# An encoder layer on eight cores: SSM projection pass by pass behind a constant tile, last LayerNorm on VectorE

## The chip, the cores and the metric

One Trainium2 chip; the kernel is one program on all 8 of its cores, which never talk to each other. The metric is device time in microseconds of the slowest core, as the median of several runs. A core has TensorE (matmuls into PSUM), VectorE, ScalarE, GpSimd, and DMA queues that are issued from SyncE (SP), ScalarE or GpSimd.

## The reference, cut to what matters

One layer of a hybrid encoder, 1024 tokens, width 1024. What the change touches is the projection `z = x @ w_in + b_in` (of its columns the SSM input `su` and the forget logits `ff`) and the last LayerNorm:

```python
z = x @ w_in + b_in
fq, fk, fv, ff, su, cq, ck, cv, g_fox, g_ssm, g_ca = jnp.split(z, np.cumsum(_SPLITS)[:-1], axis=-1)
...
x = _layer_norm(DN_ALPHA * x + h, ln_g[l, 2], ln_b[l, 2])     # h = conv FFN of x

def _layer_norm(x, g, b):
    mu = jnp.mean(x, axis=-1, keepdims=True)
    var = jnp.mean(jnp.square(x - mu), axis=-1, keepdims=True)
    return (x - mu) * lax.rsqrt(var + LN_EPS) * g + b
```

In between stand three token mixers with gates, a cross-attention into 256 memory tokens, and the gated MLP with a causal convolution; the change does not touch them.

## The kernel before, in words

Each core makes the output of its own 128 tokens. Since attention and the SSM look back, it also works on a window of NX = 1026 tokens that ends with its own. x comes in transposed, as KD = 8 tiles of 128 features x 1026 tokens (`XRAW`); the program's other inputs come as 87 weight slots of 1 MB and some small tensors.

Projections that feed keys, values and the SSM are made from split numbers: a float32 tensor is rounded to a shorter form (`XH`, `WH`, on ScalarE), the remainder is `XL`, `WL` (on VectorE), and a product is the sum of three matmuls: high x high, high x low, low x high.

**The head.** SP issues, for k = 0 to 7, the load of x tile k and of the 256 columns of weight slot 0 that belong to it (semaphore `xraw[k]`). ScalarE first places the forget-gate weights in `WF` (cleared before by GpSimd), then for each k rounds x (`x_hi`), then the weights (`w0_hi`), L1341 to L1344; at k = 0 it then waits for the SSM's rates, which it loaded itself. VectorE for each k subtracts for `XL` (`x_lo`), then `WL` (`w0_lo`), L1698 to L1704, with short chains of SSM set-up steps between the tiles. TensorE runs `pe_first` (L524): for each k the forget logits (four float32 matmuls over 256 tokens each, L531), and then, for each of the 7 blocks of 128 earlier tokens, the three split matmuls of 256 columns into that block's PSUM bank (L539): 21 matmuls per k, 168 in all. Behind them come two bias matmuls per block (`pe_su_bias`, L520), the core's own tokens (`pe_own`, L555), then the blocks of the other projections (`pe_block`, L572 and L580).

**The middle.** Every engine's order is written out by hand in the block of that engine; counting semaphores tie them. Loads go round a ring of weight buffers and are issued by SP when the stage that used the buffer is done.

**The tail.** The last stage, `pe_down` (L1083), makes four quarters of the row, 256 columns each. For each, VectorE adds the residual into `YT` (L1145) and takes `bn_stats` (L1148). After the last, `dve_rows` (L1150) aggregates mean and variance; ScalarE takes the square root (`act_rows`, L1167); VectorE makes 1/std with one Newton step and -mean/std (`stat(6)`); then each quarter goes ScalarE (`YT * 1/std - mean/std`, L1172), VectorE (times gain `GROW`, L1164), GpSimd (plus bias `BROW`, `pool_rows`, L1179), and SP stores it (L1216). `GROW` and `BROW` were loaded long before.

Of the kernel before, what the change touches and what calls it, by code (L numbers as in the profile page):

```python
# [18 lines left out]
F32 = mybir.dt.float32  # L19
F32R = mybir.dt.float32r  # L20
BF16 = mybir.dt.bfloat16
ALU = mybir.AluOpType
ACT = mybir.ActivationFunctionType
# [3 lines left out]
P = 128  # L27
D = 1024
# [126 lines left out]
OUTER = 7  # L155
# [95 lines left out]
def hybrid_layer(nc, xT, x_own, memT, w_slots, w_ff, b_ff, b_cols, su_bias, valid_u, valid_k, fox_halo_mask,  # L251
                 ca_mask, ca_halo_mask, halo_on, g_row, b_row, back_count, lam_re, lam_im, log_dt, b_re, b_im, c_re, c_im,
                 ssm_d, rel, rel_halo, conv, ln_cols, cum_scratch, out):
    with ExitStack() as ctx:
        sem = lambda name: ctx.enter_context(nc.semaphore(name))
# [27 lines left out]
        IDN, ONES = at("IDN", 184, P), at("ONES", 184.5, P)  # L283
# [53 lines left out]
        YT, XFT = at("YT", 149.5, D), at("XFT", 153.5, D)  # L337
        GROW, BROW = at("GROW", 157.5, D), at("BROW", 161.5, D)
# [5 lines left out]
        bank = lambda b: PS[:, b * HALF:(b + 1) * HALF]  # L344
# [4 lines left out]
        xh, xl = v3(XH, KD, NX), v3(XL, KD, NX)  # L349
# [20 lines left out]
        def raw_piece(q):  # L370
# [40 lines left out]
        lns = [{n: sem(f"ln{k}_{n}") for n in ("mean", "centred", "squared", "var", "veps", "sqrt", "rstd",  # L411
                                               "normed0", "normed", "scaled0",
                                               "scaled", "masked")} for k in range(2)]
        ln3 = {n: sem("ln3_" + n) for n in ("params", "turned", "copied", "stats", "step", "sqrt", "ready",
                                              "normed", "scaled", "shifted")}
        xa = {n: sem("xa_" + n) for n in ("s", "max", "nmax", "exp", "rsum", "p", "t", "copied",
                                          "halo_cols", "pv", "out")}
        conv_step, gelu_done = sem("conv_step"), sem("gelu_done")
# [104 lines left out]

        def pe_first(pe):  # L524

            pe.wait_ge(wff_ready, 1)
            for k in range(KD):
                pe.wait_ge(xraw[k], 32)
                for c in range(S // FFT):
                    x0 = k * NX + K0 + FFT * c  # L530
                    mm = pe.matmul(bank(6)[FFM * c:FFM * c + FFM, 0:FFT], wf[:, k, :], XRAW[:, x0:x0 + FFT],  # L531
                                   start=(k == 0), stop=(k == KD - 1))
                if k == KD - 1:
                    mm.then_inc(ff_done, 1)
                pe.wait_ge(x_lo, k + 1)
                pe.wait_ge(w0_lo, k + 1)
                for b in range(OUTER):
                    for x_, w_ in ((xh, wh), (xh, wl), (xl, wh)):
                        pe.matmul(bank(block_bank(b))[:, 0:256], x_[:, k, P * b:P * b + P], w0_slice(w_, k),  # L539
                                  start=(k == 0 and x_ is xh and w_ is wh), stop=False)  # L540
            pe.wait_ge(sub_hi, 2)
            pe.wait_ge(sub_lo, 1)
            for j in range(OUTER):
                pe_su_bias(pe, j)
# [605 lines left out]
        def dve_rows(dve, chain):  # L1150
            dve.wait_ge(ln3["stats"], 4)
            chain(dve.bn_aggr(STATS[:, 24:26], STATS[:, 0:24]))
            dve.tensor_scalar(stat(2), stat(1), LN_EPS, None, ALU.add).then_inc(ln3["step"], 1)
            dve.wait_ge(ln3["sqrt"], 1)
            chain(dve.reciprocal(stat(4), stat(3)))
            chain(dve.tensor_tensor(stat(5), stat(4), stat(4), ALU.mult))
            chain(dve.tensor_tensor(stat(5), stat(5), stat(2), ALU.mult))
            chain(dve.tensor_scalar(stat(5), stat(5), -0.5, 1.5, ALU.mult, ALU.add))
            chain(dve.tensor_tensor(stat(4), stat(4), stat(5), ALU.mult))
            dve.scalar_tensor_tensor(stat(6), stat(0), -1.0, stat(4), ALU.mult, ALU.mult).then_inc(ln3["ready"], 1)  # L1160
            dve.wait_ge(ln3["params"], 32)
            for j in range(4):
                dve.wait_ge(ln3["normed"], j + 1)
                dve.tensor_tensor(quarter(YT, j), quarter(YT, j), quarter(GROW, j), ALU.mult).then_inc(  # L1164
                    ln3["scaled"], 1)

        def act_rows(act):  # L1167
            act.wait_ge(ln3["step"], 1)
            act.activation(stat(3), stat(2), ACT.Sqrt).then_inc(ln3["sqrt"], 1)
            act.wait_ge(ln3["ready"], 1)  # L1170
            for j in range(4):
                act.activation(quarter(YT, j), quarter(YT, j), ACT.Identity, bias=stat(6),  # L1172
                               scale=stat(4)).then_inc(ln3["normed"], 1)

        def pool_rows(pool):
            pool.wait_ge(ln3["params"], 32)
            for j in range(4):
                pool.wait_ge(ln3["scaled"], j + 1)
                pool.tensor_tensor(quarter(YT, j), quarter(YT, j), quarter(BROW, j), ALU.add).then_inc(  # L1179
                    ln3["shifted"], 1)  # L1180

        block = ctx.enter_context(nc.Block())

# [1 line left out]
        @block.sync  # L1185
        def _(sp_):
            def load(n):
                if n < NA:
                    if n == RAW_A:
                        sp_.wait_ge(w0_lo, KD)  # L1190
                    elif n > RAW_A:
                        for h in range(2):
                            wait_lo(sp_, 2 * (n - RAW_A) + h)
                    if n in (RAW_A, RAW_A + 1):
                        sp_.wait_ge(blk_done, OWN0 + 2 * (n - RAW_A) + 2)
                elif HOME_GATE[n] >= 0:
                    sp_.wait_ge(pair_done, HOME_GATE[n] + 1)
                elif HOME[n] < RAW_A:
                    for h in range(2):
                        wait_lo(sp_, 2 * (NA - RAW_A + HOME[n]) + h)  # L1200
                elif HOME[n] < 4:
                    sp_.wait_ge(blk_done, last_block(NA - 2) + 1)
                else:
                    sp_.wait_ge(blk_done, N_BLOCKS)
                sp_.dma_start(RAWS[HOME[n]][:, :], w_slots[n]).then_inc(raw[HOME[n]], 16)

            for k in range(KD):
                sp_.dma_start(XRAW[:, k * NX:(k + 1) * NX], xT[k]).then_inc(xraw[k], 16)
                c0 = k * 256
                sp_.dma_start(RAWS[HOME[0]][:, c0:c0 + 256], w_slots[0][:, c0:c0 + 256]).then_inc(xraw[k], 16)  # L1210
            sp_.wait_ge(xraw[X_AHEAD], 32)
            for n in range(1, N_SLOTS):
                load(n)
            for j in range(4):
                sp_.wait_ge(ln3["shifted"], j + 1)
                sp_.dma_start(out[:, j * 256:(j + 1) * 256], quarter(YT, j)).then_inc(out_stored, 16)  # L1216
            sp_.wait_ge(out_stored, 64)


        @block.gpsimd  # L1220
        def _(pool):
            pool.memset(WF[:, :], 0.0).then_inc(wff_clear, 1)
            for rows_ in (VROWR, SUBH, SUBL):
                pool.memset(rows_[:, :].bitcast(F32), 0.0).then_inc(bias_clear, 1)
            pool.memset(IDN[:, :], 0.0)
            pool.memset(IDB[:, :], 0.0)
            pool.memset(CMB[:, :], 0.0)
            pool.memset(ONES[:, :], 1.0 / D)
            pool.memset(BP[:, :], 0.0)
            pool.memset(CT[:, :], 0.0).then_inc(pool_set, 1)  # L1230
            pool.wait_ge(pool_set, 1)
# [93 lines left out]
            for dst, src in ((GROW, g_row), (BROW, b_row)):  # L1325
                pool.dma_start(dst[:, :], src.partition_broadcast(P)).then_inc(ln3["params"], 16)
            pool_ln_end(pool, 1, rt, OWN)
            pool_rows(pool)


        @block.scalar
        def _(act):
# [7 lines left out]
            act.activation(wf[:, :, 0:8], v3(WFF, KD, 8), ACT.Copy).then_inc(wff_ready, 1)  # L1340
            for k in range(KD):  # L1341
                act.wait_ge(xraw[k], 32)
                act.activation(xh[:, k, :], XRAW[:, k * NX:(k + 1) * NX], ACT.Copy).then_inc(x_hi, 1)
                act.activation(w0_slice(wh, k), w0_slice(raw_piece, k), ACT.Copy).then_inc(w0_hi, 1)  # L1344
                if k == 0:
                    act.wait_ge(rates, 48)
                    act.activation(spv(4), spv(2), ACT.Exp).then_inc(sa, 1)
                elif k == 1:
                    act.wait_ge(su, EXP_STEP)
                    act.activation(spv(6), spv(5), ACT.Exp).then_inc(sa, 1)  # L1350
                    act.activation(spv(23), spv(5), ACT.Exp, scale=float(P)).then_inc(sa, 1)
                elif k == 4:
                    act.wait_ge(su, SIN_STEP)
                    act.activation(spv(11), spv(9), ACT.Sin)
                    act.activation(spv(12), spv(10), ACT.Sin).then_inc(sa, 1)
# [269 lines left out]
        def _(dve):  # L1625
# [70 lines left out]
                unit(E(0, m), E(1, m))  # L1696

            for k in range(KD):  # L1698
                dve.wait_ge(x_hi, k + 1)
                TT(xl[:, k, :], XRAW[:, k * NX:(k + 1) * NX], xh[:, k, :].bitcast(F32),  # L1700
                   ALU.subtract).then_inc(x_lo, 1)
                dve.wait_ge(w0_hi, k + 1)
                TT(w0_slice(wl, k), w0_slice(raw_piece, k), w0_slice(wh, k).bitcast(F32),
                   ALU.subtract).then_inc(w0_lo, 1)  # L1704
                if k == 0:
                    rates_in()
                elif k == 2:
                    angles()
                elif k == 3:
                    half_angles()  # L1710
                elif k == 5:
                    first_step()
                elif k == 6:
                    doubled(1)
# [349 lines left out]
```

## Time and profile before

| | |
|---|---|
| median of 3 runs | 636.85 us (636.71 to 637.59) |
| the profiled execution | 636.35 us |
| its span, slowest core | 634.5 us; all cores 630.3 to 634.5 |
| TensorE matmuls | 597.2 us busy, 94% of the span |
| VectorE / ScalarE / GpSimd | 52% / 32% / 15% |
| HBM read | 107.23 MB, 170 GB/s over the span |
| granted TensorE clock, mean | 0.983 on the slowest core |

The span runs from the first to the last instruction of a core; the execution's time holds a little more, before and behind it. A row of the timeline tells when an instruction or a merged run of them began and how long it took; the durations of neighbours overlap, so the pitch (start to start) tells what one costs in a run. Where a row is marked with a bracket, it says how long the engine had been idle and what ended that.

### The profile page before, as it was taken

What the parts mean: (1) busy time and instruction counts of PE and PEld (TensorE: products, weight loads), DVE (VectorE), ACT (ScalarE), POOL (GpSimd) and SP (SyncE); (2) the same over time, 40 slices, a digit from 0 to 9 for tenths busy, and PEclk for the clock granted to TensorE, in tenths of its full rate; (3) what the DMA queues carried; (4) which work ended last, traced back from release to release, by engine and by line L of the source; (5) the groups of instructions that cost most, each with busy time, mean ns of one, the idle gap of its engine ahead of it and who ended that gap; (6) DMA issues with size and microseconds to landing.
All of it is one profiled execution on the core that took longest, in us unless ns stands there. A gap on an engine that the chain in (4) does not pass through costs nothing.

```text
span 634.5 us, 11842 instructions; the slowest of 8 cores (630.3 to 634.5 us)
## 1 busy us (share of the span) xinstructions
PE 597.2 (94%) x4939; PEld 559.2 (88%) x4939; DVE 328.4 (52%) x875; ACT 203.0 (32%) x405; POOL 95.2 (15%) x164
## 2 busy tenths in 40 slices
PE   4999999999999999999998998999999599999992
PEld 3899887899999999988897898999989599999992
DVE  2799982547675861234615555332430424446882
ACT  3727223202122212343534441413333121114651
POOL 3300000000243656022222310000101100000002
PEclk9999999999999999999998998999999989999997
DMA  8723222020223242999977848996669849999100
GB/s 222 223 64 76 68 67 66 1 68 2 67 68 99 71 114 94 264 318 316 306 267 206 235 141 258 339 327 205 203 195 260 270 127 260 300 288 297 59 1 33
DMA packets 19610, 108.56 MB, mean 171 GB/s; under 512 B 3346, under 2 KB 4914, under 8 KB 8420
## 3 DMA queue, kind: packets, MB, share of 16 engines
q1 hardware_dynamic: 15408, 97.01, 49.8%
q0 software_dynamic: 3568, 10.73, 6.6%
q8 instruction: 39, 0.64, 0.4%
q10 hardware_dynamic: 580, 0.06, 0.1%
q14 instruction: 15, 0.12, 0.1%
HBM read 107.23 MB, written 0.56 MB: 170 GB/s over the span
## 4 chain that ended last, share of the span: by engine, by line
PE 90%; DVE 6%; ACT 2%; DMA 1%; issue 1%; POOL 0%; POOLq 0%; SPq 0%; DVEq 0%
PE PS L512 31%; PE PS L572 16%; PE PS L580 12%; PE PS L1587 8%; PE PS L1099 5%; PE PS L539 4%; PE PS L767 2%; PE PS L781 2%; DVE SB L893 1%; PE PS L614 1%; PE PS L829 1%; PE PS L555 1%; DMA RAW<-in_w_slots 1%; DVE SB L875 1%; PE PS L651 1%; PE PS L664 1%
## 5 line engine op out<-in xcount | busy, mean ns | idle before, releaser
L512 PE MATMUL PS<-XF,RAW 128*128 128x130 f32 x832 | 96.2, 279 | 6.0 <-DVE XF L983 6.0
L512 PEld LDWEIGHTS PS<-XF,RAW 128*128 128x128 f32 x832 | 95.8, 194 | 6.3 <-issue 6.3
L572 PE MATMUL PS<-WH,XH 128*128 128x256 f32 x280 | 80.3, 287 | 0.0
L572 PE MATMUL PS<-WL,XH 128*128 128x256 f32 x280 | 78.6, 281 | 0.0
L572 PE MATMUL PS<-WH,XL 128*128 128x256 f32 x280 | 78.6, 281 | 0.0
L512 PE MATMUL PS<-XRES,RAW 128*128 128x130 f32 x512 | 61.6, 280 | 0.0
L512 PEld LDWEIGHTS PS<-XRES,RAW 128*128 128x128 f32 x512 | 59.9, 195 | 1.2 <-issue 1.0
L572 PEld LDWEIGHTS PS<-WH,XH 128*128 128x128 f32 x280 | 52.7, 188 | 2.3 <-ACT VC L593 0.4
L572 PEld LDWEIGHTS PS<-WL,XH 128*128 128x128 f32 x280 | 52.8, 188 | 0.0
L572 PEld LDWEIGHTS PS<-WH,XL 128*128 128x128 f32 x280 | 52.7, 188 | 0.0
L580 PE MATMUL PS<-XH,WH 128*128 128x512 f32 (+1 forms) x128 | 46.6, 364 | 0.0
L580 PE MATMUL PS<-XH,WL 128*128 128x512 f32 (+1 forms) x128 | 46.0, 360 | 0.0
L580 PE MATMUL PS<-XL,WH 128*128 128x512 f32 (+1 forms) x128 | 46.0, 359 | 0.0
L875 DVE CUSTOM_DVE_ANT_0 SB<-PS,MB 128x1024 f32<-128x1024 f32 (+1 forms) x16 | 16.4, 1025 | 36.4 <-PE PS L767 20.0
L492 DVE TENSOR_TENSOR WKL<-RAW,WKH 128x1024 fp32r<-128x1024 f32 x16 | 18.9, 1220 | 21.2 <-ACT WKH L485 21.2
L1484 ACT ACTIVATE GL<-CV 128x128 f32<-128x128 f32 x22 | 6.8, 310 | 65.6 <-DVE CV L1948 65.6
L580 PEld LDWEIGHTS PS<-XH,WH 128*128 128x128 f32 x128 | 24.1, 188 | 3.3
L580 PEld LDWEIGHTS PS<-XH,WL 128*128 128x128 f32 x128 | 24.1, 188 | 2.8
L580 PEld LDWEIGHTS PS<-XL,WH 128*128 128x128 f32 x128 | 24.1, 188 | 2.7
L715 POOL TENSOR_TENSOR YG<-T 128x130 f32<-128x130 f32 x16 | 7.7, 480 | 125.4 <-DVE T L680 125.3
L1946 DVE TENSOR_SCALAR CV<-PS,CONV 128x128 f32<-128x128 f32 x22 | 9.0, 409 | 32.5 <-PE PS L512 32.5
L1137 DVE TENSOR_TENSOR WDL<-RAW,WDH 128x1024 fp32r<-128x1024 f32 (+1 forms) x24 | 25.7, 1127 | 0.0
(364 smaller groups left out, 1291.4 us busy)
## 6 DMA issues: line engine op xcount, KB each, us to landing
RAW<-in_w_slots SPq DMA_DIRECT2D x87, 1024.0 KB, 7.4
XRAW<-in_xT SPq DMA_DIRECT2D x8, 513.0 KB, 8.6
MB<-cum_scratch POOLq DMA_DIRECT2D x8, 512.0 KB, 17.0
MB<-in_rel POOLq DMA_DIRECT2D x8, 320.0 KB, 9.2
RAW<-in_w_slots SPq DMA_DIRECT2D x8, 128.0 KB, 11.7
MRAW<-in_memT POOLq DMA_DIRECT2D x1, 1024.0 KB, 19.6
XRES<-in_x_own POOLq DMA_DIRECT2D x1, 520.0 KB, 6.0
GROW<-in_g_row POOLq DMA_DIRECT2D x1, 512.0 KB, 9.2
```

The lines of the kernel that those rows point to most:

```text
L492: dve.tensor_tensor(WKL[HOME[n]][:, c], RAWS[HOME[n]][:, c], WKH[i % 2][:, c].bitcast(F32), ALU.subtract).then_inc(mem_lo, 1)
L512: mm = pe.matmul(dst[:, f, :], w[:, c0:c0 + P], x[:, k, :], start=(k == 0), stop=(k == nk - 1))
L539: pe.matmul(bank(block_bank(b))[:, 0:256], x_[:, k, P * b:P * b + P], w0_slice(w_, k), start=(k == 0 and x_ is xh and w_ is wh), stop=False)
L572: mm = pe.matmul(dst[:, 0:256], x_[:, k, p0:p0 + P], w_(q)[:, w], start=(k == 0 and x_ is xh and w_ is wh), stop=(k == KD - 1 and x_ is xl ...
L580: mm = pe.matmul(dst[:, 0:n], w_(q)[:, w], x_[:, k, p0:p0 + n], start=(k == 0 and i == 0), stop=(k == KD - 1 and i == 2))
L767: mm = pe.matmul(PS[:, c0:c0 + w], q[r, p, HALO:OWN], keys[r, p, k0 + c:k0 + c + w], start=True, stop=(kind != "fox" or not last))
L781: mm = pe.transpose(turn_bank(u, g)[:, i * P:(i + 1) * P], src[:, col:col + P], IDN[:, :])
L875: dve.tensor_tensor_reduce(prob_tile(u)[:, 0:n], PS[:, c0:c0 + n], bias, 1.0, LOWEST, ALU.add, ALU.max, MX[:, b:b + 1]).then_inc(s_sum, 1)
L1099: mm = pe.matmul(dst, hp_tile(x, k), w, start=(k == 0 and i == 0), stop=(k == FF_TILES - 1 and i == 2))
L1137: dve.tensor_tensor(WDL[HOME[q // 2]][:, c0:c0 + w], raw_piece(q)[:, 0:w], WDH[d % WD_RING][:, 0:w].bitcast(F32), ALU.subtract).then_inc(w ...
L1587: mm = pe.matmul(dst[:, f, :], a, b, start=(k == 0 and t == 0), stop=(k == KD - 1 and t == 2))
L1946: ins = TS(cv, x_, tap(2), tap(3), ALU.mult, ALU.add)
```

## The change

In the head, TensorE first runs twelve matmuls of the constant tile `ONES` on itself, into bank 7, as soon as GpSimd has cleared `WF` (the clearing of `ONES` is moved ahead of it). For each k, ScalarE rounds the weights before x, VectorE subtracts for the weights before x, and TensorE goes through the 7 blocks once for each of the three products instead of making all three for a block; each pass waits for its own operand. In the tail, the four ScalarE and the four GpSimd steps go. VectorE makes `(YT - mean) * GROW` for each quarter before it waits for the square root, and `YT * (1/std) + BROW` after it; the stores wait for that.

```diff
         def pe_first(pe):
+            pe.wait_ge(wff_clear, 1)
+            for _ in range(12):
+                pe.matmul(bank(7)[:, 0:P], ONES[:, :], ONES[:, :], start=True, stop=True)
             pe.wait_ge(wff_ready, 1)
...
-                pe.wait_ge(x_lo, k + 1)
-                pe.wait_ge(w0_lo, k + 1)
-                for b in range(OUTER):
-                    for x_, w_ in ((xh, wh), (xh, wl), (xl, wh)):
+                for x_, w_, done in ((xh, wh, x_hi), (xh, wl, w0_lo), (xl, wh, x_lo)):
+                    pe.wait_ge(done, k + 1)
+                    for b in range(OUTER):
                         pe.matmul(bank(block_bank(b))[:, 0:256], x_[:, k, P * b:P * b + P], w0_slice(w_, k),
                                   start=(k == 0 and x_ is xh and w_ is wh), stop=False)
...
             dve.tensor_scalar(stat(2), stat(1), LN_EPS, None, ALU.add).then_inc(ln3["step"], 1)
+            dve.wait_ge(ln3["params"], 32)
+            for j in range(4):
+                dve.scalar_tensor_tensor(quarter(YT, j), quarter(YT, j), stat(0), quarter(GROW, j), ALU.subtract,
+                                         ALU.mult).then_inc(ln3["scaled"], 1)
             dve.wait_ge(ln3["sqrt"], 1)
...
             chain(dve.tensor_tensor(stat(4), stat(4), stat(5), ALU.mult))
-            dve.scalar_tensor_tensor(stat(6), stat(0), -1.0, stat(4), ALU.mult, ALU.mult).then_inc(ln3["ready"], 1)
-            dve.wait_ge(ln3["params"], 32)
             for j in range(4):
-                dve.wait_ge(ln3["normed"], j + 1)
-                dve.tensor_tensor(quarter(YT, j), quarter(YT, j), quarter(GROW, j), ALU.mult).then_inc(
-                    ln3["scaled"], 1)
+                dve.wait_ge(ln3["scaled"], j + 1)
+                dve.scalar_tensor_tensor(quarter(YT, j), quarter(YT, j), stat(4), quarter(BROW, j), ALU.mult,
+                                         ALU.add).then_inc(ln3["shifted"], 1)
...
-            act.wait_ge(ln3["ready"], 1)
-            for j in range(4):
-                act.activation(quarter(YT, j), quarter(YT, j), ACT.Identity, bias=stat(6),
-                               scale=stat(4)).then_inc(ln3["normed"], 1)
-
-        def pool_rows(pool):
-            pool.wait_ge(ln3["params"], 32)
-            for j in range(4):
-                pool.wait_ge(ln3["scaled"], j + 1)
-                pool.tensor_tensor(quarter(YT, j), quarter(YT, j), quarter(BROW, j), ALU.add).then_inc(
-                    ln3["shifted"], 1)
...
+            pool.memset(ONES[:, :], 1.0 / D)
             pool.memset(WF[:, :], 0.0).then_inc(wff_clear, 1)
...
-            pool.memset(ONES[:, :], 1.0 / D)
...
                 act.wait_ge(xraw[k], 32)
+                act.activation(w0_slice(wh, k), w0_slice(raw_piece, k), ACT.Copy).then_inc(w0_hi, 1)
                 act.activation(xh[:, k, :], XRAW[:, k * NX:(k + 1) * NX], ACT.Copy).then_inc(x_hi, 1)
-                act.activation(w0_slice(wh, k), w0_slice(raw_piece, k), ACT.Copy).then_inc(w0_hi, 1)
...
             for k in range(KD):
+                dve.wait_ge(w0_hi, k + 1)
+                TT(w0_slice(wl, k), w0_slice(raw_piece, k), w0_slice(wh, k).bitcast(F32),
+                   ALU.subtract).then_inc(w0_lo, 1)
                 dve.wait_ge(x_hi, k + 1)
                 TT(xl[:, k, :], XRAW[:, k * NX:(k + 1) * NX], xh[:, k, :].bitcast(F32),
                    ALU.subtract).then_inc(x_lo, 1)
-                dve.wait_ge(w0_hi, k + 1)
-                TT(w0_slice(wl, k), w0_slice(raw_piece, k), w0_slice(wh, k).bitcast(F32),
-                   ALU.subtract).then_inc(w0_lo, 1)
```

## Rows read from the trace of the kernel before

**Rows 1.** List of cores (span, granted clock), and the page's chain by engine

```profile
core 0: 634.5 us, clock 0.983
...
PE 90%; DVE 6%; ACT 2%; DMA 1%; issue 1%; POOL 0%; POOLq 0%; SPq 0%; DVEq 0%
```

**Rows 2.** Timeline of core 0, head: start us, us, engine line op out<-in

```profile
0.74 0.31 POOL L1222 MEMSET WF<- 128x256 f32 x1 [0.29 <-POOLq L2056]
...
7.47 1.06 ACT L1343 ACTIVATE XH<-XRAW 128x1026 fp32r<-128x1026 f32 x1 [2.35 <-DMA RAW<-in_w_slots]
...
8.44 0.40 ACT L1344 ACTIVATE WH<-RAW 128x256 fp32r<-128x256 f32 x1
8.57 1.23 DVE L1700 TENSOR_TENSOR XL<-XRAW,XH 128x1026 fp32r<-128x1026 f32 x1 [8.57 <-ACT XH L1343]
...
11.74 0.22 ACT L1347 ACTIVATE SP<-SP 128x16 f32<-128x16 f32 x1 [2.91 <-DMA SP<-in_log_dt]
...
20.34 1.06 ACT L1343 ACTIVATE XH<-XRAW 128x1026 fp32r<-128x1026 f32 x1 [2.73 <-DMA RAW<-in_w_slots]
```

**Rows 3.** Chain that ended last, core 0, head: start us, us, what

```profile
10.28 4.82 PE PS L539 x21
...
19.09 2.68 PE PS L539 x21
...
38.03 1.67 PE PS L520 x14
```

**Rows 4.** The same chain on core 4 (three rows), then on core 3

```profile
9.96 4.82 PE PS L539 x21
14.79 1.01 PE PS L531 x8
...
18.46 0.57 PE PS L531 x8
...
8.32 4.22 PE PS L539 x21
```

**Rows 5.** L555 and L1099, core 0 then 3: ns min/median/max, first and last start

```profile
L555 PE MATMUL PS<-XRAW,RAW x64: 273/275/276, 39.5 to 46.6; 128*128 128x130 f32 x64
...
L555 PE MATMUL PS<-XRAW,RAW x64: 272/275/276, 36.9 to 43.9; 128*128 128x130 f32 x64
...
L1099 PE MATMUL PS<-WDH,HPH x88: 280/283/365, 590.8 to 622.2; 128*128 128x256 f32 x88
...
L1099 PE MATMUL PS<-WDH,HPH x88: 280/283/365, 586.6 to 618.0; 128*128 128x256 f32 x88
```

**Rows 6.** Timeline of core 0, VectorE's second split and its first user

```profile
61.73 2.34 DVE L438 TENSOR_TENSOR WL<-RAW,WH 128x1024 fp32r<-128x1024 f32 x2
...
69.10 0.48 PE L580 MATMUL PS<-XH,WH 128*128 128x512 f32 x1
```

**Rows 7.** Timeline of core 0, two VectorE steps that don't wait for each other

```profile
51.65 0.42 DVE L1752 TENSOR_TENSOR BTMP<-BRAW,SP 128x256 f32<-128x256 f32 x1
51.99 0.42 DVE L1753 TENSOR_TENSOR BBAR<-BRAW,SP 128x256 f32<-128x256 f32 x1
```

**Rows 8.** Timeline of core 0, tail; then instructions on YT (as rows 5), and landing

```profile
624.00 0.15 DVE L1153 TENSOR_SCALAR STATS<-STATS 128x1 f32<-128x1 f32 x1
...
624.42 0.16 DVE L1155 RECIPROCAL STATS<-STATS 128x1 f32<-128x1 f32 x1 [0.27 <-ACT STATS L1169]
...
625.39 0.16 DVE L1160 SCALAR_TENSOR_TENSOR STATS<-STATS 128x1 f32<-128x1 f32 x1
...
626.86 3.26 POOL L1179 TENSOR_TENSOR YT<-YT,BROW 128x256 f32<-128x256 f32 x4 [119.41 <-DVE YT L1164]
...
L1164 DVE TENSOR_TENSOR YT<-YT,GROW x4: 424/611/939, 626.3 to 627.9; 128x256 f32<-128x256 f32 x4
L1216 SPq DMA_DIRECT2D out_dram<-YT x4: 332/338/347, 627.7 to 630.1; - x4
...
DMA to landing us min/median/max: 1.8/1.8/1.9
```

More of the change, by code:

```diff
@@ L413, in hybrid_layer @@
                                                "scaled", "masked")} for k in range(2)]
-        ln3 = {n: sem("ln3_" + n) for n in ("params", "turned", "copied", "stats", "step", "sqrt", "ready",
-                                              "normed", "scaled", "shifted")}
+        ln3 = {n: sem("ln3_" + n) for n in ("params", "turned", "copied", "stats", "step", "sqrt",
+                                              "scaled", "shifted")}
         xa = {n: sem("xa_" + n) for n in ("s", "max", "nmax", "exp", "rsum", "p", "t", "copied",
@@ L1327, in _ @@
             pool_ln_end(pool, 1, rt, OWN)
-            pool_rows(pool)
         @block.scalar
```

## The prediction

> **What bounds the kernel now.** I read the list of cores first, then the shares of the chain that ended last, then the chain and the timeline at the two ends that the change touches. The slowest core spans 634.5 us, and TensorE holds 90% of its chain [rows 1]. So engines other than TensorE matter only where TensorE waits for them: before its first long run, and after its last matmul.
>
> The head: x tile 0 and its weights land at 7.47 on core 0; ScalarE rounds x, then the weights (0.40); VectorE subtracts x (1.23) and then the weights; only then, at 10.28, do the 21 matmuls of k=0 begin [rows 2, 3]. They take 4.82 us, 0.23 each. Those of k=2 take 2.68, 0.128 each [rows 3]. For 256 columns 0.23 us is about 1.2 GHz and 0.128 about 2.4 GHz, each with a little for the start. The mean granted clock of 0.983 [rows 1] does not say where the slow stretches lie; I go by the time of one matmul. Core 4 is slow for all 21 and for the 8 matmuls behind them too (1.01 against 0.57 at full speed); core 3 needs 4.22 for the 21, which at 0.1 us saved by each fast one makes six fast ones [rows 4]. So an unbroken run turned fast after 3.3 us (core 3) to 5.8 us (core 4).
>
> The tail: from the variance (624.00) VectorE and ScalarE work in turn; then each quarter of the row goes ScalarE, VectorE, GpSimd, store. GpSimd is the slowest of the three, 3.26 us for four, and ends at 630.12 [rows 8]. The store behind it takes 0.34 to issue and 1.8 to land [rows 8].
>
> **Part 1, the passes.** Rounding the weights first puts 0.40 us before x: x is rounded at 7.47 + 0.40 + 1.06 = 8.93 [rows 2], and the first pass (seven matmuls of rounded x with rounded weights) needs nothing else, so it starts at about 9.05 and not 10.28: 1.2 earlier. The second pass needs the weights' remainder, VectorE's first step now, ready at about 8.3 (0.42 [rows 7] behind the rounding). The third needs that of x: 8.95 + 1.23 = 10.18; at full speed two passes of 7 x 0.128 end at 10.8, at half speed at 12. Neither wait holds anything up; behind each stands only the pass that needs it. Matmuls and weight loads are as many as before.
>
> **Part 2, the constant tile.** The 12 matmuls start when WF is cleared. The clearing of ONES now comes ahead of it; it has half as many columns, so costs less than WF's 0.31, and the start is at 1.4 at the latest instead of 1.05 [rows 2]. Behind this new wait on TensorE stand only the forget-gate matmuls. A float32 matmul of this width is two records of about 0.113 us (64 records from 39.5 to 46.6) [rows 5]; 24 of them take 2.7 us at full speed, 5.4 at half, so they end by 6.8. Core 0's data comes at 7.47, so they hide completely. On core 3, whose data comes about 2 us earlier, they may hold the forget-gate matmuls up by about one us; core 3 is 4 us ahead of the slowest, and this costs nothing. What they buy: 5.4 us lies inside the 3.3 to 5.8 us after which the runs of before turned fast, so most cores turn, perhaps not all. Whether a core keeps the clock over the gaps that follow (6.8 to 7.6, 8.2 to 9.0) the trace of before can't tell.
>
> Held clock, core 0: k=0 ends at 9.05 + 2.7 = 11.75. Then a wait that was not there: x tile 1. ScalarE is stuck behind the rates until 11.74 [rows 2], and then needs 0.22 + 0.40 + 1.06, to 13.4. Passes of k=1 run from 13.5 to 16.2, the forget-gate matmuls 0.57 more [rows 4], and k=2 starts at 16.75 against 19.09 [rows 3]: 2.3 earlier. From there TensorE is again the slower party: x tile 4, which lands late (20.34 [rows 2]), is rounded at 21.8, and TensorE wants it two steps of 3.25 on, at 23.25. Clock not held: 1.2 earlier if the fast stretch also begins earlier by this much, 0.6 if it begins at the old moment; I take 0.9. The slowest of eight cores decides, and the cores' clocks turn at different moments, so I take 1.8 of the range 0.6 to 2.3.
>
> Does it reach the end? Core 3 starts the next stage at 36.9 against 39.5 on core 0, and its last matmul stage at 586.6 against 590.8 [rows 5]: a lead from the head is not given back (it even grew by 1.6, which I take for luck with the clock in later gaps). VectorE's own chain is not moved by the change: its split of the second weights ends at 64.07, and TensorE needs it at 69.10, or 66.8 after the change [rows 6]: 2.7 us of slack. The load queues (SP's, GpSimd's) issue on the same counts; nothing is moved past them but one short clear.
>
> **Part 3, the tail.** Removed: four ScalarE steps, four GpSimd steps, the step for -mean/std (0.2). Added: four VectorE steps before the square root is used, four behind it in place of four. Two 128x256 float32 steps that don't wait for each other start 0.34 apart (0.42 long) [rows 7]; they are tensor_tensor, and I take this for the scalar_tensor_tensor too. First four: 624.10 to 625.54, over the square root (0.4), which they hide. The reciprocal queues behind them: 625.46 instead of 624.42; five dependent steps of 0.195 (624.42 to 625.39 [rows 8]) end at 626.42. Second four: starts 626.45, 626.79, 627.13, 627.47, end at 627.89. GpSimd ended at 630.12: 2.2 earlier. The stores now come 0.34 apart, which is what one issue costs (0.338) [rows 8]; four of 128 KB so close I charge 0.1. Gain 2.1. Bounds: 2.4 if the small steps overlap better; 0.1 if each of the eight costs the median of the four VectorE steps now, 0.611: 624.1 + 4 x 0.611 + 1.0 + 4 x 0.611 = 630.0. I take the near end, since the shortest of those four took 0.424, as in rows 7, and only they run beside GpSimd's [rows 7, 8]. The Trainium skill, "SBUF — State Buffer", section "Who interferes with whom", says that a VectorE instruction with two SBUF inputs contends with a GpSimd instruction that reads SBUF and that the later one is blocked entirely. With no GpSimd step left it supports 2.1; a complete block would have made the old tail longer than the trace has it (4 x (0.42 + 0.85) = 5.1 from 626.3, 631.4 against 630.12), so by the trace they share more than the rule allows.
>
> **Sum.** Span 634.5 - 1.8 - 2.1 = 630.6. The profiled execution took 636.35, 1.85 more than its span; 632.45. The median of the runs, 636.85, lies 0.5 above it, and so I say 632.9.
>
> **The rivals.**
> - The clock is not held (head gain 0.6 to 1.2, tail as above): 633.8. For it: the gaps of about 1 us twice, and one unlucky core of eight is enough. Against: the gaps are short beside the run. 27%.
> - The head's gain is given back downstream, VectorE or the weights becoming the bound: 634.7. Against it rows 5 and 6. 7%.
> - The eight VectorE steps cost 0.61 each (part 3's far end): nearly the head alone, 634.9. 6%.
> - Slower: going round the banks. Today three matmuls in a row write one PSUM bank; after the change each of the 168 writes another than the one before it (112 more changes). If a change costs TensorE more than 3.9/112 = 0.035 us, the kernel is no faster, and if the pauses keep the engine at 1.2 GHz through k=1 to 7, that is 147 x 0.102 = 15 us: 632.9 + 1.8 - 1.2 + 15 = 648.5. Against it: the 14 bias matmuls change the bank every second time and take 1.67 us, 0.119 each, as fast as any [rows 3]. 3%. The Trainium skill, "TensorE: Matmul & The Clock Gate", section "A second HAM failure mode: psum-queue depth-cycling", describes such a kernel, whose pauses between banks made the clock fall again and again; by that rule the head would come out as in this rival.
>
> **Numbers.** Forecast 57%, the rivals 27, 7, 6 and 3. The range: from 631.0 (head 3 on all cores that matter, tail 2.4, and half a us of scatter) to 634.8 (the second rival). No change that can be told is within 0.2%, 1.3 us, thus above 635.6: part of the fourth case and of the scatter, 4%; slower 3%; faster 93%.
>
> **What would show it.** 24 records on ONES before 7 us, and k=0's 21 matmuls at about 0.12 us each if the clock is held, 0.21 if not; the first at about 9.0. Stage L555 at 36.9 to 38.5 on the slowest core instead of 39.5. No GpSimd row in the tail; the eight VectorE steps at 0.34 apart; the last store issued at about 627.9 on core 0's old clock instead of 630.1, and no sooner than 0.34 after the third. I am wrong if L555 starts no earlier, if the new steps start more than 0.45 apart, or if the lead at L555 is gone at L1099.

## The result, and the profile after

The changed kernel takes 630.9 us (median of the runs, 629.9 to 632.5); the kernel before took 636.8 beside it. The ratio is 0.9909, with a 95% interval of 0.9891 to 0.9926, so 5.8 us (4.7 to 6.9) are gone. The forecast was 632.9, a gain of 3.9. The profiled execution took 631.11, with a span of 629.3.

The list of cores and the page's chain by engine, of the changed kernel (answering to [rows 1]):

```profile
core 0: 626.0 us, clock 0.988
...
core 7: 629.3 us, clock 0.983
...
PE 90%; DVE 6%; ACT 2%; DMA 1%; issue 1%; DVEq 0%; SPq 0%
```

TensorE still holds 90% of the chain, and POOL and POOLq have left it. So the question is again what happens at the two ends.

**The head.** The timeline of TensorE in the changed kernel, first on core 0 (five rows), then on core 5 (two), core 7 (three), core 1 (two) and core 6 (two). Columns: start, duration, engine, line, operation, out<-in, count, and in brackets the idle time before it with what ended it. L528 is the constant tile, L541 the three passes, L534 the forget gate.

```profile
1.26 5.49 PE L528 MATMUL PS<-ONES 128*128 128x128 f32 x24 [1.26 <-POOL WF L1216]
6.67 0.73 PE L534 MATMUL PS<-XRAW,WF 128*32 128x256 f32 x8
7.33 1.10 PE L541 MATMUL PS<-WH,XH 128*128 128x256 f32 x7
8.27 1.00 PE L541 MATMUL PS<-WL,XH 128*128 128x256 f32 x7
...
11.31 1.11 PE L541 MATMUL PS<-WH,XH 128*128 128x256 f32 x7 [0.63 <-ACT XH L1336]
...
12.90 1.11 PE L541 MATMUL PS<-WH,XH 128*128 128x256 f32 x7 [1.68 <-ACT XH L1336]
13.84 1.67 PE L541 MATMUL PS<-WL,XH 128*128 128x256 f32 x7
...
1.25 4.37 PE L528 MATMUL PS<-ONES 128*128 128x128 f32 x24 [1.25 <-POOL WF L1216]
9.24 1.08 PE L534 MATMUL PS<-XRAW,WF 128*32 128x256 f32 x8 [3.63 <-DMA RAW<-in_w_slots]
10.55 1.86 PE L541 MATMUL PS<-WH,XH 128*128 128x256 f32 x7 [0.22 <-ACT XH L1336]
...
7.46 0.64 PE L534 MATMUL PS<-XRAW,WF 128*32 128x256 f32 x8 [1.64 <-DMA RAW<-in_w_slots]
8.76 1.10 PE L541 MATMUL PS<-WH,XH 128*128 128x256 f32 x7 [0.67 <-ACT XH L1336]
...
7.32 0.64 PE L534 MATMUL PS<-XRAW,WF 128*32 128x256 f32 x8 [1.17 <-DMA RAW<-in_w_slots]
8.62 1.74 PE L541 MATMUL PS<-WH,XH 128*128 128x256 f32 x7 [0.67 <-ACT XH L1336]
```

Core 0: the tile runs almost up to the data, the passes of k=0 take 1.0 us for seven products (full speed), and a wait of 0.63 for x tile 1 does no harm. Core 5: k=0 is fast as well, but then TensorE waits 1.68 us for x tile 1, runs seven products fast, and falls to half speed (seven products in 1.7). Core 7: the tile itself turned fast (24 records in 4.37, where core 0 needed 5.49), its data came 3.63 us after the tile's end, and k=0 ran at half speed again. The length of the wait alone does not decide: core 1 waited 1.64 us for its data and ran k=0 at full speed, core 6 waited 1.17 us and ran it at half speed, and core 4 lost the clock after 1.82. So five of the eight cores had the clock for k=0, and two of these five (2 and 5) lost it at k=1. The granted clock of core 7, by stretches of 2 us (the column after the five engines' busy times and counts), shows this fall:

```profile
4.00:6.00 2.00, 1.62 (x13) 1.43 (x12) 0.00 (x0) 0.99 (x1) 1.75 (x5) 1.00 0.80 207
6.00:8.00 2.00, 0.00 (x0) 0.00 (x0) 0.00 (x0) 0.26 (x1) 0.15 (x1) 0.92 0.55 162
8.00:10.00 2.00, 0.76 (x8) 0.23 (x8) 0.42 (x1) 0.87 (x2) 0.00 (x0) 0.50 0.93 299
```

It is 1.00 in the stretch in which the tile ends, 0.92 and then 0.50 (1.2 GHz) behind the idle stretch. What holds x tile 1 up on core 5 stands in ScalarE's timeline there:

```profile
6.48 1.04 ACT L1336 ACTIVATE XH<-XRAW 128x1026 fp32r<-128x1026 f32 x1
11.38 0.22 ACT L1339 ACTIVATE SP<-SP 128x16 f32<-128x16 f32 x1 [3.86 <-DMA SP<-in_log_dt]
11.50 0.40 ACT L1335 ACTIVATE WH<-RAW 128x256 fp32r<-128x256 f32 x1
```

ScalarE sits 3.86 us behind the transfer of the rates (L1339) and only then rounds the weights and x of k=1.

**The tail.** It answers to [rows 8]. Core 7, the timeline:

```profile
622.65 1.66 DVE L1158 SCALAR_TENSOR_TENSOR YT<-YT,STATS,GROW 128x256 f32<-128x256 f32 x4
...
625.20 1.67 DVE L1168 SCALAR_TENSOR_TENSOR YT<-YT,STATS,BROW 128x256 f32<-128x256 f32 x4
```

The instructions on YT there (ns min/median/max, first and last start), and the landing of the stores:

```profile
L1168 DVE SCALAR_TENSOR_TENSOR YT<-YT,STATS,BROW x4: 480/480/486, 625.2 to 626.4; 128x256 f32<-128x256 f32 x4
L1209 SPq DMA_DIRECT2D out_dram<-YT x4: 348/436/445, 625.7 to 627.1; - x4
...
DMA to landing us min/median/max: 1.7/1.9/1.9
```

And the end of the chain of waits, which now stays with VectorE:

```profile
626.08 0.79 DVE YT L1168 x2
```

The large steps start 0.395 apart ((1.67 - 0.48)/3), the last ends at 626.87, its store is issued at 627.1 and the span ends at 629.3.

The stations of all eight cores, from the profiled executions:

| mean of 8 cores, us | before | after |
|---|---|---|
| k=0's weights and x there, to first product of k=0 | 2.80 | 1.47 |
| the same, to first matmul of the next stage (L555, now L557) | 31.7 | 30.3 |
| from there to the start of the last product | 581.7 | 582.0 |
| from there to the issue of the last store | 7.68 | 6.01 |
| from there to the end | 4.4 | 2.4 |

The first two rows are the head, counted from ScalarE's first rounding step, so that the moment at which a core's data comes is taken out; the third says that nothing is given back in between; the last two are the tail. From the start of the last product to the end it was 12.05 to 12.06 before on every core, and it is 8.27 to 8.74 now, 8.39 in the mean: 3.66 us less. The forecast had 2.1 for it. This is where the prediction fell short.

### The profile page after: what moved, and what is told of

The parts are those of the page before. It is cut to its first block, busy times and chain, and to the rows that moved or that the text cites. A ratio compares the mean times of both kernels' runs of the same rounds, so it can differ in the third digit from the quotient of the medians.

```text
span 629.3 us, 11876 instructions; the slowest of 8 cores (626.0 to 629.3 us)
## 1 busy us (share of the span) xinstructions
PE 599.9 (95%) x4963; PEld 561.9 (89%) x4963; DVE 329.1 (52%) x878; ACT 201.4 (32%) x401; POOL 91.9 (15%) x160
## 4 chain that ended last, share of the span: by engine, by line
PE 90%; DVE 6%; ACT 2%; DMA 1%; issue 1%; DVEq 0%; SPq 0%
PE PS L512 31%; PE PS L574 16%; PE PS L582 12%; PE PS L1579 7%; PE PS L1101 5%; PE PS L541 4%; PE PS L783 2%; PE PS L769 2%; DMA RAW<-in_w_slots 1%; DVE SB L895 1%; PE PS L616 1%; PE PS L831 1%; PE PS L557 1%; DVE SB L877 1%; PE PS L653 1%; PE PS L666 1%
```

## The experiments

Each gives the time and its ratio to the kernel before (95% interval). "Tail" below is the time from the start of the last product to the end, in the trace. "Head" is the mean over the eight cores from ScalarE's first rounding step to the next stage. Between the runs of one kernel the slowest core changes, and one profile's spans say less than these two. The head still scatters: the four profiles that have the changed kernel's head and nothing else new in it (its own, and those of the head alone, of the GpSimd addition and of the GpSimd clearing, below) have 30.3, 29.9, 29.5 and 30.3, and two with the head of before 31.7 and 31.9. The runs were made in groups, each with the kernel before beside it (medians 636.4 to 636.8), so runs of different groups are compared by their ratios.

**The halves.** Only the last LayerNorm changed:

```
- act: four Identity steps; dve: four multiplications; pool: four additions
+ dve: 4 x scalar_tensor_tensor(YT, YT, stat(0), GROW), rstd, 4 x (YT, YT, stat(4), BROW)
```

> The kernel before with the new tail alone. Theory (GpSimd's way out): in the trace of before the span ends 2.5 us after the last store is in, in that of after 0.34 us after it; GpSimd's steps at the end hold up the end of the program. Then the tail alone is worth 3.8 us: 633.0, and the span ends about 8.3 us after the last matmul starts instead of 12.05. Rival (the tail is worth the 2.1 us of the prediction, and the rest of the gain of 5.9 came from the head): 634.7.

632.9 us, ratio 0.9935 (0.9914 to 0.9957): 4.1 us from the tail alone; tail 8.25 to 8.49 on all cores. Only the head changed (tile and passes):

> The kernel before with the constant tile and the passes, the tail as it was. Theory (tail 3.8): the head is worth 5.9 - 3.8 = 2.1, so 634.7. Rival (tail 2.1): the head is worth 3.8, so 633.0.

634.65 us, 0.9965 (0.9949 to 0.9980): 2.2 us; head 29.9 against 31.7, tail 12.06 as before. Both came out as the first of their two theories had it. 4.1 and 2.2 add up to the whole within the intervals, and the excess over the forecast lies in the tail.

**Which part of the head.** The passes and the new order of rounding, no tile:

```
-            for _ in range(12):
-                pe.matmul(bank(7)[:, 0:P], ONES[:, :], ONES[:, :], start=True, stop=True)
```

> The kernel before with the passes and the weights rounded first, without the constant tile. Theory: the first matmuls begin 1.2 us sooner, at 1.2 GHz, so 0.6 to 1.2 us are won: 635.6 to 636.2. Rival (the tile is worth nothing, since the clock falls again in the gaps that follow it, as on core 7 of the changed kernel): the same as the run with both, about 634.7.

634.9 us, 0.9971 (0.9955 to 0.9987); head 30.0. The theory missed: the passes alone take 1.8 us, and the run stands where the rival had it, 0.2 above the one with both. In the trace the first product comes 1.38 earlier than before (1.42 against 2.80), and in the mean 15 of k=0's 21 products are slow, not 18. The tile alone, over the old order of steps:

> The kernel before with the 12 products of the constant tile alone (24 records), the products and the tail as before. Theory (a raised clock is worth something only where x arrives within a micro-second of the tile's end, and the old order of the steps starts the first of TensorE's products 1.2 us later, so the engine idles longer in between): the clock falls again before k=1 on most cores, the first k-tile stays at 0.24 us a product on them, the own blocks start at a mean of 38.3 to 38.9 as before (38.9) and the time is 636.0 to 637.2. Rival (the tile is worth about 1 us by itself, what the head lacked was the clock): mean start of the own blocks 37.9 or earlier, time 635.0 to 635.8.

636.0 us, 0.9993 (0.9983 to 1.0003); head 32.1, no better than before; the own blocks started at a mean of 39.3, a little later than either theory had it. After its k=0 forget-gate matmuls TensorE waits for the remainder of the weights, and on six of the eight cores k=0 is at half speed again. The timeline of TensorE on core 7 with the tile alone:

```profile
1.25 5.26 PE L528 MATMUL PS<-ONES 128*128 128x128 f32 x24 [1.25 <-POOL WF L1226]
8.29 0.64 PE L534 MATMUL PS<-XRAW,WF 128*32 128x256 f32 x8 [1.77 <-DMA RAW<-in_w_slots]
10.97 0.55 PE L542 MATMUL PS<-WH,XH 128*128 128x256 f32 x1 [2.05 <-DVE WL L1706]
11.32 0.41 PE L542 MATMUL PS<-WL,XH 128*128 128x256 f32 x1
11.54 0.41 PE L542 MATMUL PS<-WH,XL 128*128 128x256 f32 x1
```

The forget-gate matmuls are fast (0.64 for eight, against 1.08 without the tile), so the clock was up at 8.3; two us of waiting later the products start 0.21 apart. And both other parts without the tile:

> The changed kernel without the constant tile: the passes and the tail stay. If the passes give nearly all of the head's gain: own blocks start at a mean of 36.6 and at most 37.3 as with the passes alone, last product to end 8.3 to 8.7, time 630.4 to 631.3, the changed kernel's 630.9 within its uncertainty. Rival (the tile carries a part of the gain, as forecast, 0.7 us or more): 631.7 to 632.5.

631.8 us, 0.9928 (0.9916 to 0.9941), head 30.2. By its time this falls to the rival: it lies 0.9 above the changed kernel (1.2 by the ratios). By the trace it doesn't: the heads are the same, 30.2 and 30.3. The intervals of the two ratios overlap, and the other pair with and without the tile (the head alone, and the passes alone) stands 0.2 apart. So 24 records of the tile are worth between nothing and about 1 us; these runs can't say it more closely.

**What the tile lacks.** Two cures. The transfer of the rates is waited for one k-tile later:

```
-                if k == 0:
+                if k == 1:
                     act.wait_ge(rates, 48)
```

> The changed kernel with the two steps that wait for the SSM rates (ScalarE's Exp, VectorE's first set-up steps) moved from behind k=0 to behind k=1, and the two Exp that follow from k=1 to k=2. Theory (x tile 1 is rounded late because ScalarE stands behind the rates, so TensorE idles 0.6 to 2.3 us between k=0 and k=1, and on one core in eight its clock falls there): k=0 to k=1 takes 3.3 us instead of 3.9 to 5.3, no core shows 4.7 us from k=1 to k=2, and the median falls by 0.7 to 1.5: 629.4 to 630.2. Rival (tile 1 lands no earlier than it is rounded, so the wait only changes its name): no change, 630.9.

632.7 us, 0.9921 (0.9900 to 0.9941): nothing gained that can be told, and my expectation missed. With the rates out of the way ScalarE waits for the transfers of k=1 themselves; its timeline on core 5, k=0 and k=1:

```profile
6.09 0.42 ACT L1335 ACTIVATE WH<-RAW 128x256 fp32r<-128x256 f32 x1 [0.89 <-DMA RAW<-in_w_slots]
...
10.93 0.42 ACT L1335 ACTIVATE WH<-RAW 128x256 fp32r<-128x256 f32 x1 [3.48 <-DMA RAW<-in_w_slots]
```

From k=0 to k=1 it is still 3.3 to 5.5 us, 4.4 in the mean, where the changed kernel has 4.7. No core lost the clock at k=1, but three lost it at k=0.

The other cure is a tile that lasts until the data is there, 20 float32 products (40 records) in place of 12:

> The changed kernel with 20 matmuls on the constant tile instead of 12. Theory (on cores where the data lands late, the clock that the tile had raised falls again in the idle time before the data, 3.6 us on core 7 of the changed kernel): the eight more reach to about 8.0 us at full speed, and most first passes run at 2.4 GHz; cores with early data start up to 1 us later, but they don't decide. 0.3 to 0.8 less, 630.1 to 630.6. Rival (the late start of the others and the gap behind k=0 eat it): the same or 0.5 more.

630.4 us, 0.9910 (0.9893 to 0.9927); head 29.05. The time is the forecast one, but the ratio is that of the changed kernel (0.9909), so no gain in time is shown. The head is shorter: 29.05 here and 29.15, 29.2 and 29.3 in the three runs below with 20 products, against 29.5 to 30.3 in the four profiles with 12, 0.8 less in the mean. Core 0, TensorE's timeline:

```profile
1.25 7.28 PE L528 MATMUL PS<-ONES 128*128 128x128 f32 x40 [1.25 <-POOL WF L1216]
8.46 0.64 PE L534 MATMUL PS<-XRAW,WF 128*32 128x256 f32 x8
9.09 1.10 PE L541 MATMUL PS<-WH,XH 128*128 128x256 f32 x7
...
12.36 1.09 PE L541 MATMUL PS<-WH,XH 128*128 128x256 f32 x7
```

k=1 follows k=0 after 3.27 us with nothing in between; seven of the eight cores are under 4 us here, against one in the changed kernel's profile and four in that of the head alone. The tile now holds k=0 up (9.09, not 7.33), and pays for it: TensorE starts later and has no gap. In the four profiles with 20 products none of the 32 cores fell to half speed in k=0 to k=2; in the four with 12 named above, 17 of the 32 did, 12 of them in k=0. On core 2 of this run the clock held even behind a wait of 1.80 us for x tile 1. Both cures together:

> Both edits, 20 matmuls on the constant tile and the rates a step later. If the two gaps are what costs the clock, the gains add: 1.0 to 2.0 less than the changed kernel, 628.9 to 629.9, with k=0 to k=1 at 3.3 us on all cores. If only one of the two counts, the time of the better of the two runs.

629.4 us, 0.9890 (0.9877 to 0.9904); head 29.15, as with the longer tile alone; k=1 follows k=0 after 3.3 to 3.4 us on six cores, after 4.0 and 4.5 on two. The time is where the case in which both gains add had it, the trace is that of the longer tile alone, and the intervals of the two ratios overlap. So the length of the tile is what counts in the trace. As a time it is shown by neither run: by the ratios they are nothing and 1.2 us below the changed kernel.

**Why the tail gave more.** The theory: before, the program ended not when the last store had landed but when GpSimd, which did the last step, had closed down. The records of the program's closing line (L254), before on core 0, then after on core 7; columns are the duration in ns and the start:

```profile
L254 POOLq DRAIN  x1: 5389/5389/5389, 628.9 to 628.9; - x1
L254 SPq DRAIN  x1: 7/7/7, 632.2 to 632.2; - x1
```

```profile
L254 POOLq DRAIN  x1: 5914/5914/5914, 503.9 to 503.9; - x1
L254 DVEq DRAIN  x1: 1709/1709/1709, 625.2 to 625.2; - x1
```

DRAIN is the record that each engine's queue has at the program's closing line; it begins when the queue gets there and ends some time after the engine's last step. Before, GpSimd's DRAIN ends at 628.9 + 5.39 = 634.3, 4.17 us after its last addition (630.12), while the last store is in at 632.0. After, it is over by 510, and VectorE's ends with its last step (625.2 + 1.71 = 626.9). To test this, one GpSimd step that nobody needs behind the last VectorE step, an addition of 128x256:

```
             pool_ln_end(pool, 1, rt, OWN)
+            pool.wait_ge(ln3["shifted"], 4)
+            pool.tensor_tensor(quarter(XFT, 0), quarter(XFT, 0), quarter(XFT, 1), ALU.add)
```

> The changed kernel with one GpSimd step more (an addition of 128x256 into a tile that nobody reads) behind the last VectorE step; no store waits for it. Theory (GpSimd's way out): the step ends about 0.7 us after the last VectorE step and GpSimd's way out lasts 4.2 us from there, so the span ends about 2.6 us later than in the changed kernel, 633.5. Rival (the end waits for the stores alone): no change, 630.9.

633.9 us, 0.9951 (0.9931 to 0.9971), 3 us above the changed kernel (2.7 by the ratios); tail 11.0 on all cores, where the theory had 8.4 + 2.6. Its rows on core 0, the step and the closing line:

```profile
L1322 POOL TENSOR_TENSOR XFT<-XFT x1: 717/717/717, 626.5 to 626.5; 128x256 f32<-128x256 f32 x1
...
L254 POOLq DRAIN  x1: 4916/4916/4916, 626.5 to 626.5; - x1
```

The last store is in at 628.5, the step ended at 627.2, and the DRAIN ends at 631.4, 4.15 after the step. Whether the delay belongs to this kind of step or to the closing of the engine is told apart by another step, a clearing of 128x8 (0.10 us):

```
+            pool.memset(quarter(XFT, 0)[:, 0:8], 0.0)
```

> The changed kernel with the smallest GpSimd step behind the last VectorE step, a memset of 128x8, instead of the addition of 128x256. Theory (GpSimd's way out takes some 4.15 us from the end of whatever it did last): the step ends about 0.6 us sooner than the addition did, so from the last matmul to the end 10.4 us (8.3 in the changed kernel, 11.0 with the addition), 633.1. Rival (the way out is long only behind a two-operand step that reads SBUF): 8.3 us, 630.9.

633.05 us, 0.9947 (0.9934 to 0.9960); tail 10.37 on all cores, as the theory said (10.4). Core 0:

```profile
L1322 POOL MEMSET XFT<- x1: 98/98/98, 625.1 to 625.1; 128x8 f32 x1
...
L254 POOLq DRAIN  x1: 4277/4277/4277, 625.1 to 625.1; - x1
```

0.62 us less work, 0.63 less time: the 4.16 us behind the step are the same. So it is GpSimd's way out, for both kinds of step that were tried. It is not what every DRAIN of GpSimd costs. The one in the program's opening line, behind four short clearings, lasts 0.19 us and ends 0.05 after the last of them (kernel before, core 0):

```profile
L2056 POOLq DRAIN  x1: 186/186/186, 0.3 to 0.3; - x1
```

What the 4.15 us at the close consist of stays open; in between GpSimd has also issued transfers, and no run here goes without them.

**A shorter tail still.** On the version with both cures, the small steps for the standard deviation are laid between the four first large ones:

```
...
+            scale(0)
             dve.wait_ge(ln3["sqrt"], 1)
...
+            for n, step in enumerate(steps):
+                ins = step()
+                if n < 3:
+                    ins.then_inc(ln3["newton"], 1)
+                    scale(n + 1)
+                    dve.wait_ge(ln3["newton"], n + 1)
+                else:
+                    chain(ins)
...
```

> The changed kernel with 20 products on the tile, the rates a k-tile later (as in the run with both: 629.43), and the small steps of the standard deviation laid between the first four large VectorE steps. Theory (the five small steps cost 0.19 to 0.20 us each as a chain because each waits for the one before; a large step of 0.395 between two of them hides that wait): three of the five waits go, about 0.13 us each: last product to end falls from 8.3-8.7 to 7.9-8.3, time 629.0. Rival (the small step cannot overlap with the large one before it and costs its full 0.15 us wherever it stands): last product to end 8.2 to 8.6, time 629.3 to 629.5.

629.3 us, 0.9892 (0.9876 to 0.9909). The time is the rival's, and no gain over the version with both cures (0.9890) can be told. In the trace the theory holds: from the last product to the issue of the last store it is 5.63, 0.39 less than 6.01, and to the end 7.95 in the mean, against 8.30. VectorE's timeline on core 7:

```profile
621.30 0.48 DVE L1158 SCALAR_TENSOR_TENSOR YT<-YT,STATS,GROW 128x256 f32<-128x256 f32 x1
621.69 0.16 DVE L1161 RECIPROCAL STATS<-STATS 128x1 f32<-128x1 f32 x1
621.76 0.47 DVE L1158 SCALAR_TENSOR_TENSOR YT<-YT,STATS,GROW 128x256 f32<-128x256 f32 x1
```

A large step and a small one take 0.46 together (0.395 + 0.07), where the small one alone in the chain costs 0.19. Then the stores on two queues:

```
...
+            for j in (1, 3):
+                act.wait_ge(ln3["shifted"], j + 1)
+                act.dma_start(out[:, j * 256:(j + 1) * 256], quarter(YT, j)).then_inc(out_stored, 16)
...
```

> As the run with the interleaved steps, and the second and fourth quarter's stores are issued by ScalarE instead of SyncE. Theory (one issue takes 0.44 us where the steps end 0.395 apart, so the last store leaves some 0.15 to 0.2 late behind the queue): the last store's issue follows its step's end by 0.05 to 0.1 less than 0.3, last product to end 0.1 to 0.2 lower than in that run. Rival (the last issue waits for nothing but its own data, or ScalarE's issue is slower to start): same within 0.05, or worse by 0.1.

629.3 us, 0.9886 (0.9871 to 0.9900); tail 7.6 to 8.15 (mean 7.83) against 7.86 to 8.27 (mean 7.95). The last store now leaves 0.03 behind its data, not 0.20, so the queue was what held it up. Of these 0.17, 0.12 arrive at the end in the mean, and the landings scatter by as much. These two and the version with both cures can't be told apart by their times. By the ratios they lie 1.1 and 1.5 us below the changed kernel; the intervals still overlap with its own.

## Why the prediction was right or wrong

- **Passes: they start as forecast.** The first product comes 1.33 earlier, counted from the data (2.80 to 1.47; forecast 1.2), and none of the 168 products is held up by the change of banks: seven start within 0.94 us, 0.13 each, at full speed [rows 3], and on core 0 the granted clock reads 1.00 in every stretch of 2 us from 6 to 18. So the rival of the banks did not come true, and what the Trainium skill, "TensorE: Matmul & The Clock Gate", section "A second HAM failure mode: psum-queue depth-cycling", describes does not arise from this change of banks.
- **Tile: right in part, and the head's sum right by luck.** The tile hid completely, and on five of eight cores k=0 ran at full speed as forecast. But that "most cores turn" was not enough, because the clock had to outlast the waits behind the tile: cores 7, 4 and 6 lost it before k=0 (waits of 3.63, 1.82 and 1.17 us for the data), core 5 behind 1.68 us of waiting for x tile 1 (the wait that was foreseen), and core 2 behind two waits in a row (1.26 and 1.05). So the rival "the clock is not held" came true on cores 5 and 7, the slowest of the profile, and the stage behind the head starts at 39.28 on core 7, whose data came at 9.13, outside the 36.9 to 38.5 that were to show it. The forecast took 0.9 for the head without the clock, and 1.8 in all. The passes alone gave 1.8 (1.5 to 1.9 in the traces), and the tile of 12 products nothing in the traces and nothing to 1 us in the times. One term was too low and the other too high, and this is why 1.8 fits the measured 2.2 (1.3 to 3.2).
- **Nothing given back: as forecast.** 581.7 and 582.0 us from the next stage to the last product. The single core varies by more than the head gained (579.8 to 582.9 before, 581.5 to 583.1 after), which is why the slowest core of one profile says little of the head.
- **VectorE steps: mis-sized.** 0.395 apart, not 0.34 as for tensor_tensor in [rows 7]: eight of them cost 0.4 us more. The far end, 0.61 each, was no danger. In the kernel before, the two steps that start before GpSimd's first take 0.42 each, and only the two beside GpSimd's take 0.80 and 0.94.
- **Stores: mis-sized a little.** The last one leaves 0.2 us behind its data, where 0.1 was charged; with 0.436 an issue takes longer than the 0.338 of before and than the steps' distance. The two terms bring the forecast of 2.1 down to about 1.6; up to the last store's issue 1.66 is measured.
- **The old tail: misread.** The prediction has a complete block between VectorE and GpSimd end at 631.4, as 4 x (0.42 + 0.85), and concludes from the 630.12 of the trace that the two share more than that. The sum does not hold: the 0.85 already has the contention in it (GpSimd's last step, alone, takes 0.72), and two of the four VectorE steps started before GpSimd's first. The other two, each behind the GpSimd step that runs beside it (kernel before, core 0, two timelines):

```profile
626.86 0.85 POOL L1179 TENSOR_TENSOR YT<-YT,BROW 128x256 f32<-128x256 f32 x1 [119.41 <-DVE YT L1164]
627.20 0.80 DVE L1164 TENSOR_TENSOR YT<-YT,GROW 128x256 f32<-128x256 f32 x1
...
627.67 0.90 POOL L1179 TENSOR_TENSOR YT<-YT,BROW 128x256 f32<-128x256 f32 x1
627.92 0.94 DVE L1164 TENSOR_TENSOR YT<-YT,GROW 128x256 f32<-128x256 f32 x1
```

  Both VectorE steps end 0.28 us after the GpSimd step beside them, on all eight cores. That is how it would look if VectorE could only go on once that step was done. So this trace does not speak against a complete block. For the forecast it made no difference, since no GpSimd step is left in the tail.
- **The step that failed: what ends the program.** The forecast took the end to follow the last store by the same time as before. That the end had any other condition was a term put at nothing. Before, GpSimd's closing ended 4.17 us after its last step, the program 0.2 later, and the store had been in for 2.5 us. SyncE's waits on core 0 of the kernel before had a row for it, the first of these two (us in total, times, longest), which I had not read:

```profile
SPq L254 <- PEq L254: 2.3, 1, 2.3
SPq L254 <- DMA out_dram<-YT: 1.5, 1, 1.5
```

  The row names TensorE's queue, but TensorE's closing record had been over since 622.8; of all closing records only GpSimd's, at 634.3, ends near the end of this wait. The chain of waits of core 0 told the same at its end: it goes from POOL to POOLq and not to the store.

```profile
626.86 2.58 POOL YT L1179 x3
629.44 0.68 POOLq L254
```

  Now this wait is 0.2, and the end comes 0.4 after the last landing where it came 2.6 after it (means of the eight cores), which takes 2.2 us more away: 1.66 + 2.2, less 0.2 for landings that take longer, are the 3.66 of the tail. With the head's 1.8 to 2.2 that makes 5.5 to 5.9; 5.8 was measured. The 630.9 lie at the lower edge of the stated range, just under its 631.0, for the range had no term for this.

## What to carry to other kernels

Before you forecast a change at the end of a kernel, read what ends the program: the last store, or the closing of an engine. With GpSimd in the last step this kernel ended 4.4 us after that step, 2.2 us later than the last store alone would have had it; here it paid to give GpSimd's last work to another engine. In this kernel filling work for TensorE's clock had to last until the data was there: 40 records that did kept it on all 32 cores of four profiles, 24, which ended before it on most cores, lost it on 17 of 32. What that is worth is 0.8 us in the traces and not yet shown in the times. And run a change in parts before you believe its sum: the head's forecast was met while both of its terms were off.

## What was not expected of the hardware

- GpSimd's DRAIN ends 4.15 to 4.17 us after its last step, for an addition of 128x256 (0.72 us long) as for a clearing of 0.10 us, on every core; VectorE's ends within 0.06 us of its last step, and so does GpSimd's in the opening line. Where GpSimd finished early (503.9 + 5.9), this costs nothing.
- A scalar_tensor_tensor on 128x256 float32 from two SBUF operands starts 0.395 us after the one before it and takes 0.48; tensor_tensor 0.34 and 0.42 [rows 7].
- A VectorE step with two SBUF operands that runs beside GpSimd's additions in the kernel before ends 0.28 us after the GpSimd step beside it, on every core; it takes 0.80 and 0.94 us where it takes 0.42 alone.
- A small dependent VectorE step costs 0.19 in a chain, but 0.07 with an independent large step in front of it.
- The tile's 24 records take 5.49 us on core 0, 0.23 each, though the granted clock reads 1.00 there from the start; in this first stretch the time of one product tells the speed, and the column doesn't.
- Four stores of 128 KB issued back to back take 0.35, then 0.43 to 0.45 each; spaced as before, 0.34. On two queues by turns they take 0.34 to 0.38, and none waits for the queue.
